# Value units of the heads' stretch in pairs behind the chunk between scores and turn, and one weight chunk moved behind the first pair of heads

## The chip, the core and the metric

The kernel runs on one core of a Trainium2 chip. The metric is the device time of one execution, in microseconds (us), as a median over repeated runs. The profile is that of one execution. TensorE is called PE (its weight loads PEld), VectorE DVE, ScalarE ACT, GpSimd POOL and SyncE SP. SP and POOL also issue DMAs, each from its own instruction stream.

## What is computed

One step of a decoder layer for a prompt of 272 tokens (16 learned ones ahead of 256) and for 8 samples with 4 new tokens each and 2048 past tokens in a paged cache. Two mixers read the same projection: sparse attention, in which an indexer picks the keys, and a causal pooling. Their outputs go through one output projection, and a layer norm and a gated MLP follow. Of the attention this matters here:

```python
def sparse_attend(q, k_sel, v_sel, valid):
    ...
    s = jnp.einsum('bqgrd,bqkgd->bqgrk', qg, k_sel).astype(jnp.float32) * (Dh ** -0.5)
    s = jnp.where(valid[:, :, None, None, :], s, -jnp.inf)
    p = jax.nn.softmax(s, axis=-1).astype(v_sel.dtype)
    o = jnp.einsum('bqgrk,bqkgd->bqgrd', p, v_sel)
```

It runs twice: for the prompt (8 heads, keys and values on the chip), and for the samples, whose values are pages of the cache and have to be loaded. The output projection over the concatenated mixers is `mix = jnp.einsum('bqm,md->bqd', jnp.concatenate([a, m], axis=-1), w_out)`. The kernel does its half over `m` (the pooling) while the attention is not done yet.

## The kernel before

The kernel is one long order written out by hand, engine by engine; semaphores join the engines. PE is the engine that everything else feeds. Weights come in chunks of 128x1024 fp32 (512 KB): SP loads one into `raw` (three slots), ACT copies it into `w_hi` (L1177), DVE makes the rest `w_lo` (L1614), and PE multiplies the chunk, 24 matmuls in fp32r (L521 to L523), into the four tiles of `G`. The split of chunk f+2 is in the program of ACT and DVE at the place at which PE has chunk f.

The stretch of this case is that of the **prompt's heads**. It holds five kinds of work on PE, and the names are used from here on:

- **chunk** f (58 to 73, `m_chunk`): the pooling half of the output projection. Four chunks make a slab; after a slab's last chunk (61, 65, 69, 73) DVE adds the residual `x_m` (`keep_m`, L1835), and SP loads the next `x_m` (`load_residual`) in the fills of chunks 63, 67 and 71.
- **scores** n (`prompt_scores`, L795): six matmuls of head n. DVE and ACT then make the softmax (`prompt_soft`: L1968, ACT's L1395, L1975).
- **turn** n (`prompt_turn`, L808 and L809): transposes head n's probabilities. It waits for the softmax, `pa_n`. ACT copies the result to `prob_t` (L1403).
- **apply** p (`prompt_apply`, L820 to L827): values of a pair of heads. ACT copies the result to `a_hi` (L1407, L1409), DVE makes `a_lo` (L1993, semaphore `pa_lo`), and the scores of the next pair wait for that, as both use bank 0 of `A`.
- **unit** w (8 to 31 in this stretch, `sample_apply`, L880): 16 matmuls of the samples' attention with four pages of values, 1 MB in all. It waits for its pages (`value_landed`). After every fourth unit (w % 4 == 3) ACT copies the sum to `o_sb` (`keep_sample`, L1357) and PE gathers it (**gather** b, `sample_gather`, L896, waits for `o_kept`).

The pages of even units are issued by SP, those of odd units by POOL (`load_value_unit`, L377 and the register loads ahead of it). There are five buffers of four pages, so that the load of unit u waits until unit u-5 is done:

```python
            if u >= 10:
                eng.wait_ge(v_used, u - 4)
```

POOL has nothing else to do there: it goes through the odd units one by one. SP has the loads of chunks and of `x_m` in the same stream: in fill i it issues the load of chunk f+3, which waits for the split of chunk f, then, at 63, 67 and 71, `x_m`, then the load of unit u+4 for every even unit u of this fill.

What stands between the steps of the heads is the table `FILL`, with 24 fills, six for each pair of heads. A fill is (chunk or None, units). PE runs it so:

```python
            for p in range(NH // 2):
                for h in range(2):
                    prompt_scores(2 * p + h)
                    fill(6 * p + 2 * h)
                    prompt_turn(2 * p + h)
                    fill(6 * p + 2 * h + 1)
                prompt_apply(p)
                fill(6 * p + 4)
                fill(6 * p + 5)
```

A gather is not in the table: PE does gather b in the fill after the one with unit 4b+3, behind that fill's chunk and ahead of its units.

Of the kernel before, what the change touches and what calls it, by code (L numbers as in the profile page):

```python
# [61 lines left out]
UO = PT + DB * (2 + DQ) - 2  # L62
PQ = ((14, 50, 64, 0), (64, 104, 168, 64), (168, 104, 272, 232))
TURN = ((58, (0, 1)), (59, (2, 3)), (60, (4, 5)), (61, (6, 7)), (62, ()))
FILL = {0: (63, (8,)), 1: (None, (9,)), 2: (64, (10,)), 3: (None, (11,)), 4: (None, (12,)), 5: (None, (13,)),
# [3 lines left out]

CENTRE = (range(1, KB), tuple(k for k in range(3, KB) if k != 7))  # L70
AFFINE = (4, 10, 14)
# [40 lines left out]
def layer(nc, xT, w_iq, w_ik, w_in, w_out, w_up, w_down, kT_cache, v_cache, ik_cache, pages,  # L112
# [132 lines left out]
    with ExitStack() as ctx:  # L245
# [153 lines left out]
        def _(sp):  # L399
# [80 lines left out]
            for i in range(3 * NH):  # L480
                f, units = FILL[i]
                if f is not None:
# [35 lines left out]
        def _(pe):  # L518
# [412 lines left out]
            def fill(i):  # L931

                f, units = FILL[i]
                done = [w for w in FILL[i - 1][1] if w % 4 == 3] if i else []
                if f is not None:
# [224 lines left out]
        def _(act):  # L1160
# [5 lines left out]
            def hi(n):  # L1166
                m = n + RING - 1
                if RING <= m < MO:
                    act.wait_ge(lo_done, m - RING + 1)
                    act.dma_start(raw[:, slot_of(m), 0:8 * IKW if IK0 <= m < Q0 else CK * CW],  # L1170
                                  weight_chunk(m)).then_inc(raw_in[slot_of(m)], 16)
                c = slot_of(n)
                width = 8 * IKW if IK0 <= n < Q0 else CK * CW
                act.wait_ge(raw_in[c], 16 * loads(n))
                if n >= RING:
                    act.wait_ge(chunk_used, n - RING + 1)
                act.activation(w_hi[:, c, 0:width], raw[:, c, 0:width], ACT.Copy).then_inc(hi_done, 1)  # L1177
# [181 lines left out]
            def keep_mix(g):  # L1359
                act.wait_ge(o_read, 5 * (g + 1))  # L1360
                act.wait_ge(s_rsum, 1)
                act.activation(o_mix[:, g, :], A[:, 3, 128 * g:128 * g + 128], ACT.Copy,
                               scale=stat[:, 16 + g:17 + g]).then_inc(mix_kept, 1)
# [18 lines left out]
            def fill(i):  # L1382
                f, units = FILL[i]
                if f is not None:
                    hi(f + 2)
                if i and 15 in FILL[i - 1][1]:
                    keep_mix(0)
                for w in units:
                    if w % 4 == 3:
                        keep_sample(w // 4)  # L1390
# [203 lines left out]
        def _(dve):  # L1594
# [384 lines left out]
            def fill(i):  # L1979
                f, _ = FILL[i]  # L1980
                if f is not None:
                    lo(f + 2)
                    if f % 4 == 1:
                        keep_m(SL_M + (f - MO) // 4, f)
# [366 lines left out]
```

## Time and profile before

| | us |
|---|---|
| median of 3 runs | 1316.54 |
| lowest and highest | 1315.35 to 1317.11 |
| span of the profiled execution | 1314.4 |
| busy PE / DVE / ACT / POOL | 1292.0 / 788.6 / 599.5 / 191.2 |
| heads' stretch, scores 0 to chunk 72 | 302.1 to 386.3 |

The span goes from the first to the last instruction of the profiled execution; the median lies 2.1 us above it, for what stands around it. A timeline row gives the start, the duration, the engine, the line, what is written from what, and in brackets the idle time before it. Matmuls are pipelined, so that the time a step takes on PE is the distance from its start to the start of the next step, and not its duration.

### The profile page before, as it was taken

How to read it: one execution, taken by the hardware profiler on the slowest of the kernel's cores; microseconds unless marked ns; L12 is line 12 of the kernel's file. 1: busy time of each engine (PE TensorE's matmuls, PEld its weight loads, DVE VectorE, ACT ScalarE, POOL GpSimd, SP SyncE). 2: the span in 40 equal slices, each digit the busy share in tenths (PEclk: the TensorE clock that was granted, in tenths of full speed). 3: DMA queues.
4: the chain of work that ended last, by engine and by line, in shares of the span. 5: the costliest groups of instructions: out<-in, count | busy, mean ns of one | idle time of the engine just before them, and what ended most of it. 6: DMA issues, size and time to landing. Idle time of an engine off the chain costs nothing.

```text
span 1314.4 us, 25332 instructions
## 1 busy us (share of the span) xinstructions
PE 1292.0 (98%) x9652; PEld 1206.4 (92%) x9652; DVE 788.6 (60%) x1302; ACT 599.5 (46%) x978; POOL 191.2 (15%) x305
## 2 busy tenths in 40 slices
PE   9999999999999999999999999999999999999995
PEld 9978777776669999999999999999999999999995
DVE  5658877774436898765565566556556545443434
ACT  5443322343334576654555455455455333333433
POOL 4510000013210130110010001001000500120203
PEclk9999999999999999999999999999999999999998
DMA  9878999989976555555555555555555655555552
GB/s 288 228 209 304 315 373 357 284 306 386 367 260 217 154 150 171 151 173 170 165 154 170 173 150 175 166 170 150 174 169 152 200 164 165 169 161 163 166 169 72
DMA packets 101020, 271.39 MB, mean 206 GB/s; under 512 B 13369, under 2 KB 23938, under 8 KB 100770
## 3 DMA queue, kind: packets, MB, share of 16 engines
q1 hardware_dynamic: 85010, 221.74, 54.7%
q10 hardware_dynamic: 8464, 28.88, 6.6%
q0 software_dynamic: 7424, 19.15, 4.1%
q8 instruction: 76, 1.25, 0.4%
q14 instruction: 46, 0.38, 0.1%
HBM read 264.54 MB, written 5.18 MB: 205 GB/s over the span
## 4 chain that ended last, share of the span: by engine, by line
PE 88%; issue 4%; DMA 2%; DVE 2%; POOLq 1%; ACT 1%; SPq 1%; POOL 0%; ACTq 0%; DVEq 0%
PE G L521 27%; PE G L522 26%; PE G L523 26%; PE A L880 2%; PE A L695 2%; DMA k_ring<-in_kT_cache 2%; POOLq L316 1%; PE A L795 1%; PE A L711 0%; POOL ik_a L1079 0%; DVE w_lo L1614 0%; PE A L808 0%; DMA ik_a<-in_ik_cache 0%; SPq L337 0%; PE A L622 0%
## 5 line engine op out<-in xcount | busy, mean ns | idle before, releaser
L1614 DVE TENSOR_TENSOR w_lo<-raw,w_hi 128x1024 fp32r<-128x1024 f32 (+1 forms) x352 | 434.1, 1233 | 381.7 <-ACT w_hi L1177 380.6
L1177 ACT ACTIVATE w_hi<-raw 128x1024 fp32r<-128x1024 f32 (+1 forms) x352 | 371.7, 1056 | 485.4 <-PE G L523 440.4
L521 PE MATMUL G<-x_hi,w_hi 128*128 128x290 f32 (+1 forms) x1664 | 499.8, 300 | 0.9 <-ACT k_t L1311 0.9
L522 PE MATMUL G<-x_lo,w_hi 128*128 128x290 f32 (+1 forms) x1664 | 494.3, 297 | 0.0
L523 PE MATMUL G<-x_hi,w_lo 128*128 128x290 f32 (+1 forms) x1664 | 491.3, 295 | 0.0
L521 PEld LDWEIGHTS G<-x_hi,w_hi 128*128 128x128 f32 x1664 | 312.2, 188 | 9.0 <-issue 7.6
L522 PEld LDWEIGHTS G<-x_lo,w_hi 128*128 128x128 f32 x1664 | 314.0, 189 | 0.2
L523 PEld LDWEIGHTS G<-x_hi,w_lo 128*128 128x128 f32 x1664 | 312.1, 188 | 0.0
L521 PE MATMUL G<-h_hi,w_hi 128*128 128x288 f32 x704 | 208.6, 296 | 0.0
L522 PE MATMUL G<-h_lo,w_hi 128*128 128x288 f32 x704 | 207.7, 295 | 0.0
L523 PE MATMUL G<-h_hi,w_lo 128*128 128x288 f32 x704 | 207.0, 294 | 0.0
L523 PEld LDWEIGHTS G<-h_hi,w_lo 128*128 128x128 f32 x704 | 132.6, 188 | 0.0
L522 PEld LDWEIGHTS G<-h_lo,w_hi 128*128 128x128 f32 x704 | 132.2, 188 | 0.1
L521 PEld LDWEIGHTS G<-h_hi,w_hi 128*128 128x128 f32 x704 | 131.9, 187 | 0.1
L2155 DVE SCALAR_TENSOR_TENSOR conv<-u_ext,cp_sb,conv 128x304 f32<-128x304 f32 x176 | 90.2, 533 | 38.5 <-ACT conv L1534 35.4
L1148 POOL COPY c_state<-u_ext 128x36 f32<-128x36 f32 x44 | 13.3, 303 | 371.4 <-ACT u_ext L1520 328.8
L1125 POOL COPY u_ext<-c_state 128x32 f32<-128x32 f32 x44 | 36.5, 860 | 167.5 <-DVE conv L2155 123.2
L521 PE MATMUL G<-y_hi,w_hi 128*128 128x292 f32 x192 | 57.4, 299 | 0.0
L522 PE MATMUL G<-y_lo,w_hi 128*128 128x292 f32 x192 | 56.9, 296 | 0.0
L523 PE MATMUL G<-y_hi,w_lo 128*128 128x292 f32 x192 | 56.8, 296 | 0.0
L1534 ACT ACTIVATE conv<-u_ext,cp_sb 128x304 f32<-128x304 f32 x88 | 51.4, 636 | 0.0
L521 PE MATMUL G<-m_hi,w_hi 128*128 128x290 f32 x128 | 40.3, 315 | 0.0
(355 smaller groups left out, 1364.2 us busy)
## 6 DMA issues: line engine op xcount, KB each, us to landing
raw<-in_w_up SPq DMA_DIRECT2D x176, 512.0 KB, 3.6
raw<-in_w_down SPq DMA_DIRECT2D x88, 512.0 KB, 3.6
k_ring<-in_kT_cache SPq DMA_DIRECT2D x128, 256.0 KB, 4.9
raw<-in_w_in ACTq DMA_DIRECT2D x48, 512.0 KB, 5.3
raw<-in_w_out SPq DMA_DIRECT2D x32, 512.0 KB, 5.9
v_ring_x<-in_v_cache SPq DMA_DIRECT2D x32, 256.0 KB, 5.2
v_ring_x<-in_v_cache POOLq DMA_DIRECT2D x28, 256.0 KB, 6.2
v_ring_p<-in_v_cache SPq DMA_DIRECT2D x20, 256.0 KB, 5.2
```

The source lines that it names most:

```text
L316: return nc.values_load_multi_w_load_instructions(pt_sb[0:1, first:first + UNIT], engines=[engine], min_val=0, max_val=NPHYS - 1)[1]
L521: pe.matmul(out, hi, xh, start=start, stop=False)
L522: pe.matmul(out, hi, xl, start=False, stop=False)
L523: return pe.matmul(out, lo, xh, start=False, stop=stop)
L695: mm = pe.matmul(A[32 * h:32 * h + 32, bank, :], q_pad[:, b, 2 * h:2 * h + 2, :], k_ring[:, slot:slot + UNIT, 128 * h:128 * h + 128], star ...
L880: mm = pe.matmul(A[32 * i:32 * i + 32, 2, :], p_tok[:, b // 4, b % 4, UNIT * u + i, :], value_slot(w, i), start=u == 0, stop=u == 3)
L1125: pool.tensor_copy(dst[:, :, :, 0:2], src).then_inc(ctx_put, 1)
L1148: pool.tensor_copy(dst, src[:, :, :, 0:2]).then_inc(tail_put, 1)
L1177: act.activation(w_hi[:, c, 0:width], raw[:, c, 0:width], ACT.Copy).then_inc(hi_done, 1)
L1534: act.activation(conv[:, j, 0:UO], u_ext[:, j, 0:UO], ACT.Identity, scale=cp_sb[:, t, 0:1], bias=cp_sb[:, t, 3:4]).then_inc(conv_a, 1)
L1614: dve.tensor_tensor(w_lo[:, c, 0:width], raw[:, c, 0:width], w_hi[:, c, 0:width].bitcast(f32), ALU.subtract).then_inc(lo_done, 1)
L2155: return dve.scalar_tensor_tensor(out=conv[:, j, 0:UO], in0=u_ext[:, j, w:w + UO], scalar=cp_sb[:, t, w:w + 1], in1=conv[:, j, 0:UO], op0= ...
```

## The change

Only the table changes. All four programs (PE, ACT, DVE, SP) read it. The order of POOL's loads stays.

```diff
-FILL = {0: (63, (8,)), 1: (None, (9,)), 2: (64, (10,)), 3: (None, (11,)), 4: (None, (12,)), 5: (None, (13,)),
-        6: (65, (14,)), 7: (None, (15,)), 8: (66, (16,)), 9: (None, (17,)), 10: (None, (18,)), 11: (67, (19,)),
-        12: (68, (20,)), 13: (None, (21,)), 14: (69, (22,)), 15: (None, (23,)), 16: (None, (24,)), 17: (None, (25,)),
-        18: (70, (26,)), 19: (None, (27,)), 20: (71, (28,)), 21: (None, (29, 30)), 22: (None, (31,)), 23: (None, ())}
+FILL = {0: (63, (8, 9)), 1: (None, ()), 2: (64, (10, 11)), 3: (None, (12, 13)), 4: (65, ()), 5: (None, ()),
+        6: (66, (14, 15)), 7: (None, ()), 8: (67, (16, 17)), 9: (None, (18,)), 10: (None, (19,)), 11: (None, ()),
+        12: (68, (20, 21)), 13: (None, ()), 14: (69, (22, 23)), 15: (None, (24,)), 16: (None, (25,)), 17: (None, ()),
+        18: (70, (26, 27)), 19: (None, ()), 20: (71, (28, 29)), 21: (None, (30, 31)), 22: (None, ()), 23: (None, ())}
```

With S for scores, C for chunk, T for turn, A for apply, u for unit and g for gather, the order on PE is this:

```
before  S0 C63 u8    T0 u9  S1 C64 u10     T1 u11         A0 g2 u12 u13
        S2 C65 u14   T2 u15 S3 C66 g3 u16  T3 u17         A1 u18 C67 u19
        S4 C68 g4 u20 T4 u21 S5 C69 u22    T5 u23         A2 g5 u24 u25
        S6 C70 u26   T6 u27 S7 C71 g6 u28  T7 u29 u30     A3 u31 g7       C72
after   S0 C63 u8 u9   T0    S1 C64 u10 u11 T1 g2 u12 u13 A0 C65
        S2 C66 u14 u15 T2 g3 S3 C67 u16 u17 T3 u18        A1 u19 g4
        S4 C68 u20 u21 T4    S5 C69 u22 u23 T5 g5 u24     A2 u25
        S6 C70 u26 u27 T6 g6 S7 C71 u28 u29 T7 u30 u31    A3 g7           C72
```

In SP's stream two things change their order: the load of chunk 69 stands ahead of that of unit 18 instead of behind it, and the load of chunk 70 with the `x_m` of slab 2 stands ahead of that of unit 20 instead of behind that of unit 22.

## Rows read from the trace of the kernel before

**Rows 1.** The page: span, and the chain that ended last, by engine.

```profile
span 1314.4 us, 25332 instructions
...
PE 88%; issue 4%; DMA 2%; DVE 2%; POOLq 1%; ACT 1%; SPq 1%; POOL 0%; ACTq 0%; DVEq 0%
```

**Rows 2.** Windows, the first ahead of the stretch: us, PE, PEld, DVE, ACT, POOL busy, PE clock, DMA share, GB/s.

```profile
240.00:250.00 10.00, 8.73 (x60) 6.41 (x59) 8.14 (x18) 1.06 (x1) 0.00 (x0) 1.00 0.95 334
...
310.00:312.00 2.00, 2.00 (x15) 1.90 (x14) 1.15 (x7) 0.00 (x0) 1.69 (x4) 1.00 1.06 408
...
362.00:364.00 2.00, 2.00 (x22) 1.14 (x24) 0.29 (x1) 0.66 (x2) 0.54 (x1) 1.00 0.93 292
```

**Rows 3.** PE's waits, whole run: in total, times, longest.

```profile
PE A L695 <- DMA k_ring<-in_kT_cache: 1.6, 2, 1.3
```

**Rows 4.** Timeline of PE, first pair: start, us, then the instruction.

```profile
302.13 1.23 PE L795 MATMUL A<-k_t,q_t 128*50 128x64 f32 x6
303.00 0.50 PE L521 MATMUL G<-m_hi,w_hi 128*128 128x290 f32 x1
...
306.50 1.06 PE L880 MATMUL A<-v_ring_x,p_tok 128*32 128x512 f32 x8
307.50 0.73 PE L808 MATMUL A<-ident,prob 50*64 50x50 f32 x5
...
308.48 0.63 PE L880 MATMUL A<-v_more_a,p_tok 128*32 128x512 f32 x3
...
316.81 0.46 PE L820 MATMUL A<-prob_t,v_tok 64*128 64x100 f32 x2
...
319.74 0.43 PE L896 MATMUL A<-o_sb,pick 128*32 128x128 f32 x8
319.99 0.60 PE L880 MATMUL A<-v_ring_p,p_tok 128*32 128x512 f32 x2
...
321.82 1.24 PE L795 MATMUL A<-k_t,q_t 128*50 128x64 f32 x6
```

**Rows 5.** Timeline of PE, end of the stretch: unit 31, gather 7, chunk 72.

```profile
383.97 1.06 PE L880 MATMUL A<-v_ring_p,p_tok 128*32 128x512 f32 x8
385.75 0.43 PE L896 MATMUL A<-o_sb,pick 128*32 128x128 f32 x8 [0.72 <-ACT o_sb L1357]
...
386.32 0.40 PE L521 MATMUL G<-m_hi,w_hi 128*128 128x290 f32 x1
```

**Rows 6.** Timelines of DVE (softmax 0, rest of apply 0) and ACT (`o_sb`).

```profile
306.48 0.73 DVE L1975 TENSOR_SCALAR prob<-prob,tiny 50x64 f32<-50x64 f32 x3
...
320.31 0.76 DVE L1993 TENSOR_TENSOR a_lo<-A,a_hi 128x308 fp32r<-128x308 f32 x2 [4.67 <-ACT a_hi L1407]
...
385.10 0.60 ACT L1357 ACTIVATE o_sb<-A 128x512 f32<-128x512 f32 x1 [0.36 <-PE A L880]
```

**Rows 7.** Timeline of POOL: it issues the pages of units 13, 29 and 31.

```profile
309.54 2.29 POOL L377 DMA_DIRECT2D v_ring_x<-in_v_cache  x4 [7.38 <-issue]
...
368.31 1.97 POOL L377 DMA_DIRECT2D v_more_a<-in_v_cache  x3 [5.74 <-issue]
...
372.62 2.29 POOL L377 DMA_DIRECT2D v_ring_p<-in_v_cache  x4 [1.81 <-issue]
```

**Rows 8.** Last pages of units 9, 13 and 31: issued when, and landing.

```profile
L377 POOL DMA_DIRECT2D v_more_b<-in_v_cache x1: 538/538/538, 298.0 to 298.0; - x1
...
DMA to landing us min/median/max: 8.8/8.8/8.8
...
L377 POOL DMA_DIRECT2D v_ring_x<-in_v_cache x2: 536/537/538, 310.7 to 311.3; - x2
...
DMA to landing us min/median/max: 6.3/7.2/8.0
...
L377 POOL DMA_DIRECT2D v_ring_p<-in_v_cache x4: 536/537/538, 372.6 to 374.4; - x4
...
DMA to landing us min/median/max: 6.0/6.4/8.3
```

## The prediction

> **What bounds the kernel now.** I read the page first: PE makes up 88% of the chain that ended last [rows 1], so a microsecond more or less on PE is one of the kernel, wherever PE has no idle time. Then the windows over the heads' stretch: PE is busy in all of each window there and its granted clock is 1.00, the upper level of 2.4 GHz [rows 2]. The same windows show the second thing that matters, the 16 DMA engines: their share is about 1.0 with some 400 GB/s for most of the stretch, and of the few places with room the one near 362 us matters below [rows 2]. So the stretch has two full resources, and PE is the one that ends it, because each load comes just early enough. Last I read the timelines for the price of each step, by the distance between starts, and for how early each page lands.
>
> **Prices of steps on PE** [rows 4]. Scores 0.87 us (302.13 to 303.00). Chunk 3.50. One unit alone 1.00 (306.50 to 307.50), since the step behind it starts only when the unit's last matmuls are through. Turn 0.98. Apply 2.93 (316.81 to 319.74). Gather 0.25. Two units in a row, 12 and 13, take 1.83 (319.99 to 321.82), not 2.00; taking a single one at 0.99 to 1.00, a unit followed by a unit costs 0.83 to 0.86, and putting one behind another gives back 0.13 to 0.17.
>
> **What is gained.** Before, three units are followed directly by a unit (12, 24, 29). After, ten are (8, 10, 12, 14, 16, 20, 22, 26, 28, 30). Seven more at 0.13 to 0.17 are 0.9 to 1.2 us; I take 0.95. The softmax has more cover: turn 0 comes 0.3 us after DVE's last step for it (306.48 + 0.73 = 307.21 against 307.50) [rows 4, 6], and the second unit adds 0.86 us of room at every turn. No turn waits today, so that gives no time.
>
> **What only changes place.** Gather 7 waits 0.72 us for `o_sb` today, as it stands right behind unit 31 (383.97 to 385.75 is 1.78 where a unit takes 1.00) [rows 5]; ACT's copy lies between [rows 6]. After, apply 3 stands between and covers it: -0.78. But gather 4 now stands right behind unit 19, where scores 4 and chunk 68 stood between: +0.78. Gathers 2, 3, 5 and 6 stand behind a turn (0.98 us) instead. The copy ends 1.73 us after its unit's start (385.70 against 383.97), and unit and turn together take 1.98, so they are covered. The two cancel.
>
> **What is lost on PE.** The scores of a new pair wait for `a_lo`, which is done 4.26 us after the apply's start (320.31 + 0.76 = 321.07 against 316.81) [rows 4, 6]. Before scores 6 stand apply 2 and two units today, some 5.0 us with the gather; after, apply 2 and unit 25, 2.93 + 1.00 = 3.93. Wait 0.33, with a signal's delay 0.4 us. Scores 2 have chunk 65 for cover (6.4 us), scores 4 unit 19 with its wait and the gather (5.0 us). Gathers 3, 4 and 6 now end ahead of scores, not of a unit. No such order stands in my rows; between nothing and the 0.57 that gather 7 with its eight matmuls more takes ahead of a chunk [rows 5] I take 0.35 us more for the three together. A turn directly followed by scores (twice), by a gather (four times) and a chunk behind an apply (once) aren't in the rows either; between -0.1 and +0.1 each I take 0. PE's part is then -0.95 + 0.4 + 0.35 = **-0.2 us**, between -0.8 and +0.6.
>
> **The moved chunk** is neutral in itself. Chunk 65's split stands in fill 0 in both orders. DVE now has the split of chunk 67 and the four adds of slab 1 between `a_lo` and softmax 2. The adds follow the chunk's tiles one by one, and softmax 2 waits for scores 2, 0.87 us behind the chunk, so they hardly hold it; if they do, the second unit's 0.86 us is the cover, and without it the turn would be late by the same. On SP chunk 69's load is moved ahead of unit 18's, and chunk 70's with four `x_m` loads ahead of unit 20's. They wait for splits of chunks 66 and 67 and the adds of slab 1, all done before units 13 and 15, which release these pages. I cost this at nothing. If a unit were held by them it would be by about the 2.3 us that POOL needs to issue four loads [rows 7], and these two units have a whole pair's work from issue to use.
>
> **The loads are the point.** The pages of unit u are asked for when unit u-5 is done. POOL needs 2.04 us from there to its first issue (unit 8 is over at 307.50, the issue is at 309.54) [rows 4, 7]. Today from the end of unit 8 to the start of unit 13 PE has 13.35 us of work (it starts 0.86 after 319.99, at 320.85). The last page is issued at 311.3 and takes 8.0 us [rows 8]: it lands at 319.3, 1.5 us early. After, unit 8 is over at 306.50 + 0.86 = 307.36, and the work up to unit 13 is u9 1.00, T0 0.98, S1 0.87, C64 3.50, u10 0.86, u11 1.00, T1 0.98, g2 0.25, u12 0.86 = 10.30 us, so that unit 13 could start at 317.66. Apply 0 no longer stands between the two units. The issue comes at 309.40. The engines are full (1.06 and 408 GB/s [rows 2]), so nothing lets these pages land sooner than 0.14 us before today's 319.3. Unit 13 then waits from 317.66 to 319.2: **+1.5 us**. Bounds: zero, if the landing stretches only because nobody needs it (nothing in the row says so), and 3.2 us, if unit 14's pages, whose issue by SP comes 1.1 us earlier, go in between: they are all in by 320.9 today. Unit 9, too, is pulled ahead, to 307.36; its last page lands at 298.0 + 8.8 = 306.8 [rows 8], so 0.5 us are left. Whatever is lost ahead of unit 13 is not lost again, since its landing is fixed.
>
> **Unit 31** has the same short lead. Today the end of unit 26 to unit 31 is 13.4 us; after it is u27 1.00, T6 0.98, g6 0.35, S7 0.87, C71 3.50, u28 0.86, u29 1.00, T7 0.98, u30 0.86 = 10.4 us, less 2.04 for POOL: 8.4 us from first issue to use. Today the last page lands 374.4 + 8.3 = 382.7, that is 10.0 us after the first issue at 372.62 [rows 7, 8]. With the same delay unit 31 would wait 1.7 us. I don't expect it: today unit 29's pages are issued at 368.31, 4.3 us ahead of unit 31's, and are still on their way. After, unit 24 stands before apply 2, so that unit 29's are issued 9.5 us ahead, partly into the room near 362 us [rows 2, 7]. From about 363 us on, units 27 to 31, chunks 73 to 75 and the residual (4 x 128 x 290 fp32) are 5 x 1.05 + 3 x 0.52 + 0.59 = 7.4 MB, at 400 GB/s over by 381.5, while unit 31 is used at about 383.3. The next shortest is unit 27: from unit 22's end u23 1.00, T5 0.98, g5 0.25, u24 1.00, A2 2.93, u25 1.00, the wait 0.4, S6 0.87, C70 3.50 and u26 0.86 are 12.8, less 2.04, or 10.7 us from first issue to use, where the two of rows 8 needed 9.8 and 10.0.
>
> **The Trainium skill** speaks against my stall. Its page "DMA: Bandwidth & Descriptors" (section "Anatomy of one DMA") gives about 2.0 us plus the bytes over 436 GB/s for one DMA of this path, which is 2.6 us for a page of 256 KB; by that unit 13's last page would be in at 313.9 and nothing waits. The row shows 8.0 us, so the trace disagrees here. The same page's section "Issuing engines are not separate DMA queues" says that DMAs of all issuing engines interleave on the same 16 engines, and with a share of 1.06 the trace agrees.
>
> **Sum.** -0.2 + 1.5 = +1.3 us on the profiled execution, 1314.4 to 1315.7. Behind chunk 72 PE goes on without a gap and all is relative to it. The median stands 2.1 us above the span: 1316.54 + 1.3 = **1317.9 us**. The clock keeps its level, I think: PE waits 1.3 us for a DMA in one place today [rows 3], around 245 us, and the granted clock of those 10 us is 1.00 all the same [rows 2]; the wait that I expect is hardly longer.
>
> **Rivals.** (A) The pages of unit 13 are there, because the landing tail of 8.0 us belongs to today's order. For it: the first page of the four took only 5.5 us. Against it: full engines. Time: only PE's part, 1316.3, by -0.2. Chance 0.17. (B) Slower side: both short leads bite. The last page takes as long after its issue as today at unit 31 as well, so +1.5 + 1.7 - 0.2 = +3.0, 1319.6. It decides from a landing of 8.4 us behind the first issue on, and passes 0.2% (2.6 us) where unit 31 loses 1.3 us. With it goes the case that unit 14's pages push unit 13's out to 320.9, which gives +2.9, 1319.4. Chance 0.25. (C) The pairs give more than I think, for instance because a turn or scores no longer has to wait for a unit's last matmuls in seven places and the orders not shown are cheap, and the pages come in time: 1316.54 - 0.8, or down to -1.2 with 0.17 per pair. Chance 0.06; it isn't over 0.2% either.
>
> **How the numbers follow.** Forecast 0.52, A 0.17, B 0.25, C 0.06. Over 0.2%, 2.6 us, is about what a measurement of this kernel can tell from no change. Faster by that needs something that isn't in these cases: 0.04. Slower: B, less its lower edge, plus the upper edge of my own case: 0.26. The rest, 0.70, is within. The range takes in A at 1316.3 and B up to 1320.0: 1316.0 to 1320.0.
>
> **What would show it.** PE's waits after: `L880 <- DMA v_ring_x` once, 1.5 us, near 318 us; `L896 <- ACT o_sb` once, 0.7, now near 346; `L795 <- DVE a_lo` 0.3 to 0.4 near 367; unit pairs 1.83 to 1.86 apart in ten places. From scores 0 to chunk 72 it should be 84.2 + 1.3 = 85.5 us. I am wrong if no unit waits for pages (A), or a second one does (B), or the stretch is longer by orders that the rows don't show.

## The result and the profile after

The changed kernel takes **1320.46 us** (11 runs, 1317.47 to 1326.94) where the kernel before takes 1315.98 us beside it (11 runs, 1315.09 to 1317.49): ratio 1.0032, 95% interval 1.0024 to 1.0041. It is slower by 0.3%, and its runs scatter over 9.5 us where those of before scatter over 2.4 us. The forecast was 1317.9 us, no measurable difference, with 1320.0 as the upper end. One run of the kernel before, beside four of the experiments, took 1397.12 us at a mean clock of 0.848; it was in a slower state of the chip and is in no comparison.

The page, and then PE's waits for the whole run (total, times, longest), which answer [rows 1] and [rows 3]:

```profile
span 1319.1 us, 25332 instructions
PE 90%; DMA 4%; DVE 2%; issue 1%; ACT 1%; SPq 1%; ACTq 0%; POOLq 0%; POOL 0%; DVEq 0%
```

```profile
PE A L880 <- DMA v_ring_x<-in_v_cache: 1.6, 1, 1.6
...
PE A L896 <- ACT o_sb L1357: 0.7, 1, 0.7
PE A L880 <- DMA v_ring_p<-in_v_cache: 0.6, 1, 0.6
...
PE A L795 <- DVE a_lo L1993: 0.3, 1, 0.3
```

The first row is unit 13, the second gather 4, the third unit 31, the last the scores of the fourth pair. Now the timeline of PE around the first pair of heads and around unit 31 (start, us, then the instruction; in brackets the idle time before it), which answers [rows 4, 5]:

```profile
306.29 1.06 PE L880 MATMUL A<-v_ring_x,p_tok 128*32 128x512 f32 x8
307.17 0.61 PE L880 MATMUL A<-v_more_a,p_tok 128*32 128x512 f32 x3
...
308.14 0.73 PE L808 MATMUL A<-ident,prob 50*64 50x50 f32 x5
...
308.81 0.31 PE L795 MATMUL A<-k_t,q_t 128*50 128x64 f32 x2
308.94 0.25 PE L809 MATMUL A<-ident,prob 104*64 104x104 f32 x1
...
309.75 0.50 PE L521 MATMUL G<-m_hi,w_hi 128*128 128x290 f32 x1
...
316.33 0.60 PE L880 MATMUL A<-v_ring_p,p_tok 128*32 128x512 f32 x2
...
318.98 1.07 PE L880 MATMUL A<-v_ring_x,p_tok 128*32 128x512 f32 x8 [1.61 <-DMA v_ring_x<-in_v_cache]
319.97 0.46 PE L820 MATMUL A<-prob_t,v_tok 64*128 64x100 f32 x2
...
324.57 0.61 PE L521 MATMUL G<-m_hi,w_hi 128*128 128x290 f32 x1
...
329.39 1.24 PE L795 MATMUL A<-k_t,q_t 128*50 128x64 f32 x6
...
384.83 1.06 PE L880 MATMUL A<-v_ring_x,p_tok 128*32 128x512 f32 x8
386.50 1.07 PE L880 MATMUL A<-v_ring_p,p_tok 128*32 128x512 f32 x8 [0.61 <-DMA v_ring_p<-in_v_cache]
```

And windows of 2 us (PE, PEld, DVE, ACT, POOL busy with counts, then the granted PE clock, the DMA engines' share and GB/s), which answer [rows 2]:

```profile
318.00:320.00 2.00, 1.02 (x9) 0.22 (x9) 0.00 (x0) 0.00 (x0) 0.54 (x1) 1.00 1.06 397
320.00:322.00 2.00, 2.00 (x10) 1.16 (x7) 0.00 (x0) 0.00 (x0) 1.62 (x4) 0.73 1.03 400
322.00:324.00 2.00, 2.00 (x5) 1.49 (x6) 0.00 (x0) 0.00 (x0) 0.52 (x1) 0.50 1.03 397
324.00:326.00 2.00, 2.00 (x8) 1.51 (x8) 0.76 (x2) 1.32 (x3) 0.00 (x0) 0.50 1.05 427
326.00:328.00 2.00, 2.00 (x11) 2.00 (x11) 1.68 (x3) 0.28 (x1) 0.00 (x0) 0.56 1.02 413
328.00:330.00 2.00, 2.00 (x15) 1.76 (x15) 1.25 (x3) 0.00 (x0) 0.00 (x0) 1.00 1.01 388
```

Those are the two things to see. PE stands still for 1.6 us because unit 13's pages are missing, and about 2 us after that the granted clock is 0.50, the lower level of 1.2 GHz, until almost 328 us, while PE is busy all the time. A window with 0.73 has 54% of its time at the lower level, one with 0.56 has 88%; with the two whole windows between them that is some 6.8 us. Apply 0 takes 4.60 us (319.97 to 324.57) instead of 2.93, chunk 65 takes 4.82 (324.57 to 329.39) instead of 3.50.

From scores 0 to chunk 72 the stretch takes 89.1 us (301.92 to 391.01) where it took 84.2: +4.9. From chunk 72 to the end both kernels take 928.1 us. So the whole difference of the spans lies in this stretch:

| part | us | how |
|---|---|---|
| new order on PE alone | -0.8 | 83.4 us with both late units' pages cut (`e8_small_both`), against 84.2 |
| unit 13 | +1.8 | 316.33 to 318.98 is 2.65, a paired unit takes 0.86 |
| unit 31 | +0.8 | 384.83 to 386.50 is 1.67 |
| lower clock in apply 0 and chunk 65 | +3.0 | 1.67 and 1.32 more than at the upper level |
| sum | +4.8 | measured +4.9 |

The other runs of the changed kernel have a time and a mean clock, but no profile. Five of the eleven have a mean clock of 0.995 or 0.996: they took 1317.47 to 1319.11 us, median 1318.32. Six have 0.989 to 0.993: they took 1320.46 to 1326.94 us. So the runs in which the clock kept its level all lie within the forecast's range, and those in which it fell all lie above it.

### The profile page after: what moved, and what is told of

It is laid out like the page before. It is cut to its first block, busy times and chain, and to the rows that moved or that the text cites. A ratio compares the mean times of both kernels' runs of the same rounds, so it can differ in the third digit from the quotient of the medians.

```text
span 1319.1 us, 25332 instructions
## 1 busy us (share of the span) xinstructions
PE 1295.3 (98%) x9652; PEld 1209.2 (92%) x9652; DVE 788.6 (60%) x1302; ACT 599.9 (45%) x978; POOL 190.8 (14%) x305
## 4 chain that ended last, share of the span: by engine, by line
PE 90%; DMA 4%; DVE 2%; issue 1%; ACT 1%; SPq 1%; ACTq 0%; POOLq 0%; POOL 0%; DVEq 0%
PE G L521 27%; PE G L522 27%; PE G L523 27%; PE A L880 2%; PE A L695 2%; DMA k_ring<-in_kT_cache 1%; DMA raw<-in_w_iq 1%; DVE w_lo L1614 1%; DMA v_ring_x<-in_v_cache 1%; DMA v_ring_p<-in_v_cache 1%; PE A L795 1%; ACT w_hi L1177 1%; PE A L711 0%; SPq L337 0%; PE A L622 0%
## 5 line engine op out<-in xcount | busy, mean ns | idle before, releaser
L522 PEld LDWEIGHTS G<-x_lo,w_hi 128*128 128x128 f32 x1664 | 314.1, 189 | 0.2
```

The source lines that it names most:

```text
L522: pe.matmul(out, hi, xl, start=False, stop=False)
```

## The experiments

Three theories were set against each other. **Gap**: missing pages leave PE idle, and this gap is what lowers the clock. **Order**: the row of turns, gathers, units and an apply without a chunk is too thin (short steps of small matmuls) and lowers the clock by itself. **Chunk**: the moved chunk and SP's changed order are at fault. The mean clock over a run is the sign of a fall: 0.994 and more is taken as a run without one, or with a short one (the end of the run, where PE is idle, is at the lower level in the kernel before too), and the profiled run of the changed kernel, with its 6.8 us at half clock, has 0.993. The sign is coarse, and it doesn't say where in the run the clock fell. No run of the kernel before in these comparisons (24, 32, 24 and 15 of them) was under 0.994.

Each kernel ran beside the kernel before, but in four groups on four chips: `e1` to `e4`; `e5`, `e6`, `e8` and `e9`; `e10` to `e13`; `e14`. The changed kernel was in none of the four. How often the clock falls can therefore be compared safely only within a group. In the second and fourth group no kernel had a wait for pages in its profiled stretch, and no run fell, so that these groups can't tell a kernel that never falls from a chip on which it would be rare.

| kernel | median us | ratio, 95% interval | stretch us | at 0.993 or less |
|---|---|---|---|---|
| changed | 1320.46 | 1.0032 (1.0024 to 1.0041) | 89.1 | 6 of 11 |
| `e1_filler` | 1319.95 | 1.0033 (1.0021 to 1.0044) | 89.0 | 2 of 6 |
| `e2_small13` | 1315.69 | 1.0007 (0.9995 to 1.0018) | 84.2 | 2 of 11 |
| `e3_13_behind_65` | 1317.74 | 1.0020 (1.0010 to 1.0030) | 84.3 | 4 of 12 |
| `e4_chunks_back` | 1324.29 | 1.0068 (1.0052 to 1.0085) | 86.8 | 4 of 6 |
| `e5_before_late13` | 1316.54 | 1.0007 (0.9998 to 1.0016) | 84.2 | 0 of 11 |
| `e8_small_both` | 1315.01 | 0.9996 (0.9987 to 1.0005) | 83.4 | 0 of 11 |
| `e6_both_behind` | 1316.56 | 1.0007 (0.9998 to 1.0016) | 84.4 | 0 of 11 |
| `e9_pairs_only` | 1316.26 | 1.0007 (0.9997 to 1.0016) | 84.1 | 0 of 11 |
| `e10_before_gap` | 1319.12 | 1.0026 (1.0012 to 1.0041) | 87.7 | 2 of 6 |
| `e11_fill_both` | 1319.52 | 1.0031 (1.0020 to 1.0042) | 87.2 | 0 of 7 |
| `e12_xm_later` | 1317.20 | 1.0010 (0.9999 to 1.0020) | 85.6 | 1 of 11 |
| `e13_before_xm_later` | 1316.63 | 1.0006 (0.9997 to 1.0015) | 84.2 | 0 of 11 |
| `e14_all_later` | 1316.55 | 1.0000 (0.9991 to 1.0009) | 83.5 | 0 of 11 |

The stretch is that of the one profiled run of each; a fall that isn't in this run is not in it.

**The gap filled with work.** The changed kernel, with this ahead of the wait of `sample_apply`:

```diff
+                if w == 13:
+                    for _ in range(8):
+                        pe.matmul(A[:, 0, 0:128], ones[:], ones[:], start=True, stop=True)
                 pe.wait_ge(value_landed(w), 16 * UNIT * value_turns(w))
```

> The changed kernel with eight matmuls on the constant tile of ones (128x128 by 128x128, about 0.21 us each by the start of the trace) ahead of unit 13's wait for its pages. The pages land no sooner. Gap theory (missing pages leave PE idle 1.6 us, and this gap with the thin work around it is what lowers the granted clock from 321 to 327 us): the idle time before unit 13 goes to about zero, unit 13 still starts near 318.9, but the granted clock stays at 1.00, apply 0 takes 2.93 instead of 4.60 and chunk 65 3.5 instead of 4.8; scores 0 to chunk 72 takes 86.1 us instead of 89.1, time about 1317.5, and little spread between runs. Order theory (the row of turn, gather, units and apply without a chunk lowers the clock, gap or no gap): clock falls all the same, stretch 89, time 1320 to 1321. Chunk theory (the loads of chunks moved ahead in SP's stream are at fault): no change against the changed kernel.

Unit 13 starts 3.00 us behind unit 12's start, 0.35 us later than without the filler, but PE works. Timeline of PE, and after it, of the same run, unit 31 and a window:

```profile
319.05 0.60 PE L883 MATMUL A<-v_ring_p,p_tok 128*32 128x512 f32 x2
...
320.02 2.05 PE L880 MATMUL A<-ones 128*128 128x128 f32 x16
322.05 1.06 PE L883 MATMUL A<-v_ring_x,p_tok 128*32 128x512 f32 x8
323.04 0.46 PE L820 MATMUL A<-prob_t,v_tok 64*128 64x100 f32 x2
...
325.98 0.40 PE L521 MATMUL G<-m_hi,w_hi 128*128 128x290 f32 x1
...
387.15 1.06 PE L883 MATMUL A<-v_ring_p,p_tok 128*32 128x512 f32 x8 [1.27 <-DMA v_ring_p<-in_v_cache]
```

```profile
388.00:390.00 2.00, 2.00 (x11) 1.01 (x7) 0.00 (x0) 0.60 (x1) 0.00 (x0) 0.80 0.03 10
```

Apply 0 is back at 2.94 us (323.04 to 325.98): with the gap filled the clock stays. But in the same run the clock falls at the second gap, unit 31's, here 1.27 us long. The expected 1317.5 us missed that: I had not counted unit 31's gap as one that can lower the clock. But the fall isn't what makes the median: four of the six runs have 0.995 or 0.996 and still took 1319.4 to 1320.0 us. In the profile the filler and the two late units cost 3.6 us without any fall: unit 13 takes 3.00 us and unit 31 2.33 us (384.82 to 387.15), where a paired unit takes 0.86. This run, the slowest of the six, doesn't decide between gap and order.

**Unit 13's pages cut, then both units' pages cut.** The changed kernel with

```diff
-                eng.dma_start(value_slot(u, i),
-                              v_cache[bass.ds(r, 1)].rearrange("a p n -> p (a n)")).then_inc(value_landed(u), 16)
+                cols = 128 if u == 13 else 512
+                eng.dma_start(value_slot(u, i)[:, 0:cols],
+                              v_cache[bass.ds(r, 1)].rearrange("a p n -> p (a n)")[:, 0:cols]).then_inc(value_landed(u), 16)
```

> The changed kernel, but of unit 13's four pages only the first 128 of 512 columns are loaded (0.26 MB instead of 1.05), so they land before PE asks for them. Left out: three quarters of unit 13's values. Everything else in the order is as in the changed kernel. Gap theory: no wait at unit 13 (it starts near 317.4), granted clock 1.00 throughout, stretch 89.1 - 1.6 - 3.0 = 84.5 us with the 0.6 us wait at unit 31 left, time about 1316.3. Order theory: the wait goes, but the clock falls behind the thin work: stretch about 87.5, time 1319. Chunk theory: a wait goes but units 18 or 20 or a chunk are late, time above 1318.

and the same with `u in (13, 31)`:

> The changed kernel, but of the pages of units 13 and 31 only the first 128 of 512 columns are loaded. Left out: three quarters of these two units' values. PE's order is exactly that of the changed kernel and neither unit waits. Gap theory: no run with a lowered clock (all 0.995 or 0.996), stretch 84.5 - 0.6 = 83.6 to 83.9 us, median 1315.3 to 1315.8, spread as before. Order theory: some runs with 0.993 and less go on as in the kernel with unit 13 cut alone (2 of 11 there), the slowest near 1320.

With unit 13 cut the median is 1315.69, but 2 of 11 runs still have a clock of 0.991, where the gap theory had expected none; unit 31's wait, 0.6 us in the profiled run, is still there, but where the clock fell in those two isn't on record. With both cut no run has, all but one lie between 1314.8 and 1316.2, and the order on PE is exactly that of the changed kernel. The order theory needed falls there; there were none, though in a group that has no fallen run at all. The stretch without missing pages is 83.4 us, 0.8 less than before.

**The late units moved, all work kept.** First only unit 13, `3: (None, (12,)), 4: (65, (13,))` in the changed table:

> The changed kernel with unit 13 moved behind apply 0 and chunk 65; all loads and all work are kept. From unit 8's end to unit 13 PE then has 6.4 us more of work, so its pages are there. Gap theory: no wait at unit 13, granted clock 1.00, one pair of units less (+0.14), stretch 84.6, time about 1316.4, that is no measurable difference from before. Order theory: nearly the same thin work stands between chunk 64 and chunk 65 (turn, gather, one unit, apply), so the clock still falls in some runs: 1318 to 1320. Chunk theory: 1320, since chunk 65 is still moved.

then also unit 31, `21: (None, (30,)), 22: (None, (31,))`:

> The changed kernel with unit 13 behind apply 0 and chunk 65, and unit 31 behind apply 3; all loads and all work kept. No unit waits for pages; the 0.7 us wait of gather 7 for o_sb is back behind unit 31, that of gather 4 stays. Gap theory: stretch 84.3 - 0.6 + 0.7 + 0.1 = 84.5, median 1316.3; lowered clocks nearly gone, as the longest wait left is 0.7 us. Order theory: 2 to 4 runs in 11 with 0.993 and less, median above 1317.

The stretches came out at 84.3 and 84.4 us. With unit 31 still early its wait was 0.5 us in the profiled run, and 4 of 12 runs had a fallen clock. That missed the gap theory's expectation: the ratio is 1.0020, slower than before, and falls in some runs are what the order theory had said. With both moved none had, and the time is that of before, as the gap theory had it. That agrees with the cut pages, with nothing left out. Whether the four fell behind unit 31's wait isn't seen, since the profiled run didn't fall; in other profiles this wait was up to 1.3 us.

**Chunks back.** The changed table with `4: (None, ())`, 65 in fill 6, 66 in 8, 67 in 11:

> Half of the change undone: pairs of units as in the changed kernel, chunks 65 to 67 back in their old fills 6, 8 and 11. Gap theory: unit 13's wait stays at 1.6 us; behind it come apply 0, a wait of about 1.3 us for a_lo ahead of scores 2 (the cover of chunk 65 is gone), and the clock falls at least as long; gather 4 gets its cover back by chunk 67 (-0.7). Stretch 89 to 91, time 1320 to 1323. Order theory: the same or worse, as chunk 65 no longer follows apply 0. Chunk theory: the loss goes with the move, so time about 1316 to 1317.

1324.29 us, the slowest of all and 1.3 us over what the gap theory had expected at most. The chunk theory had 1316 to 1317 and is out: without the moved chunk the harm is larger. Its profiled run is telling, because the clock did not fall in it. Timeline of PE and the window with the longer gap:

```profile
320.54 1.06 PE L880 MATMUL A<-v_ring_x,p_tok 128*32 128x512 f32 x8 [1.68 <-DMA v_ring_x<-in_v_cache]
325.85 1.23 PE L795 MATMUL A<-k_t,q_t 128*50 128x64 f32 x6 [1.31 <-DVE a_lo L1993]
```

```profile
318.00:320.00 2.00, 0.86 (x9) 0.00 (x0) 0.00 (x0) 0.24 (x1) 1.85 (x4) 1.00 1.04 382
```

Two gaps of 1.7 and 1.3 us, a clock of 1.00 up to 328 us, and a stretch of 86.8. In the other runs the mean clock is 0.989 to 0.994. So a fall doesn't follow every such gap, and one profile can't tell how often it does.

**Pairs without the moved chunk and without early units.** Chunks as before, units 12, 13, 24, 25, 30, 31 single:

```diff
+FILL = {0: (63, (8, 9)), 1: (None, ()), 2: (64, (10, 11)), 3: (None, (12,)), 4: (None, (13,)), 5: (None, ()),
+        6: (65, (14, 15)), 7: (None, ()), 8: (66, (16, 17)), 9: (None, (18,)), 10: (None, (19,)), 11: (67, ()),
+        12: (68, (20, 21)), 13: (None, ()), 14: (69, (22, 23)), 15: (None, (24,)), 16: (None, (25,)), 17: (None, ()),
+        18: (70, (26, 27)), 19: (None, ()), 20: (71, (28, 29)), 21: (None, (30,)), 22: (None, (31,)), 23: (None, ())}
```

> Pairs wherever the pages allow it, without the moved chunk: chunks in their old fills, units 12, 13, 24, 25, 30 and 31 single on both sides of an apply, all others of fills with a chunk in pairs. All loads and all work kept. PE's part against before: five pairs more (-0.65), scores directly behind a turn twice (-0.5), waits for a_lo ahead of scores 2 and 6 (+0.6), gathers ahead of scores (+0.3): -0.2 us; shortest way from first issue to use 10.7 us. Gap theory: no wait for pages, all runs at 0.995 or 0.996, median 1315.8, the same as before. Order theory: lowered clocks in some runs, median 1317 or more. Chunk theory: the same as before, 1316.

As expected, 1316.26 and no wait for pages: pairs as such do no harm. Two of its runs took 1319.1 and 1321.2 at a mean clock of 0.994; what they lost I don't know. `e10_before_gap` and `e11_fill_both` below have one such run each, 1323.4 and 1322.6.

**A gap in the kernel before.** To see whether a gap alone does it, the pages of unit 13 were made late in the old order. First with two extra readings of the page numbers:

```diff
+            for _ in range(2 if u == 13 else 0):
+                page_numbers(kind, UNIT * u)
             for i, r in enumerate(page_numbers(kind, UNIT * u)):
```

> The kernel before, its order untouched, but POOL reads the four page numbers of unit 13 two times more ahead of issuing its pages, some 3.3 us of delay by the 2.04 us that one such round and its way take. Nothing is left out. The pages should land near 322.6, 1.8 us after unit 13 is due. Gap theory (a wait for pages in this place costs its own length, and in part of the runs it brings the granted clock down for 3 us and more of lost time on top): wait of 1.5 to 2 us ahead of unit 13, median 1318 to 1320, wide spread, runs with a mean clock of 0.993 and less among them. Order theory (the thin work of the new order is what lowers the clock): the clock stays at 0.995 to 0.996 in all runs, median 1317.8, spread as before.

This missed: there was no wait at all. Pages of unit 13, issue and landing, first the first two, then the last:

```profile
L379 POOL DMA_DIRECT2D v_ring_x<-in_v_cache x2: 536/536/536, 312.3 to 312.9; - x2
...
DMA to landing us min/median/max: 4.4/4.7/5.0
...
L379 POOL DMA_DIRECT2D v_ring_x<-in_v_cache x1: 731/731/731, 314.1 to 314.1; - x1
...
DMA to landing us min/median/max: 6.7/6.7/6.7
```

Issued 2.8 us later (312.3 against 309.5), they took less time on the way: the last, issued at 314.1, was in at 320.8, where that of before, issued at 311.3, was in at 319.3. And PE needed it from 321.1 at the earliest, behind apply 0 and unit 12 (320.24 + 0.86). With five readings:

> The kernel before, its order untouched, with five extra readings of unit 13's page numbers by POOL ahead of issuing its pages (two extra readings put the issue 2.8 us later and made no wait). Nothing is left out. At 1.3 us a reading the issue comes near 316.2, the last page near 323, and PE should wait about 2 us ahead of unit 13, with apply 0, gather 2 and unit 12 ahead of the gap and unit 13, scores 2 and chunk 65 behind it. Gap theory (a gap of this length in this thin place is enough, whatever the order): runs with a mean clock of 0.993 and less turn up, median 1318 to 1320. Order theory (it takes the new order's row of thin work too): all runs at 0.995 or so, median 1318.0 at most, spread as before.

```profile
322.67 1.06 PE L882 MATMUL A<-v_ring_x,p_tok 128*32 128x512 f32 x8 [1.78 <-DMA v_ring_x<-in_v_cache]
```

```profile
322.00:324.00 2.00, 1.33 (x11) 0.44 (x12) 0.00 (x0) 0.00 (x0) 0.68 (x2) 1.00 0.90 299
324.00:326.00 2.00, 2.00 (x7) 1.73 (x8) 0.28 (x3) 0.00 (x0) 1.46 (x3) 0.50 1.00 377
326.00:328.00 2.00, 2.00 (x12) 2.00 (x12) 0.90 (x5) 1.00 (x5) 0.00 (x0) 0.64 1.03 416
```

1.8 us of missing pages in the old order, and the clock is at 0.50 less than 2 us later; the stretch is 87.7, of which 1.8 are the gap and the rest, 1.7, the clock. The median rose by 3.2 us, and 2 of 6 runs are at 0.993, where none of 24 of the kernel before and none of 11 of `e13_before_xm_later`, the old order without the gap, in the same group is under 0.994. The new order isn't needed for a fall.

**Both gaps filled.** As `e1_filler`, with six matmuls ahead of unit 31 as well:

> The changed kernel with eight matmuls on the ones ahead of unit 13's wait and six ahead of unit 31's. PE still gets to both units as late as before, but hardly idles. Gap theory: no lowered clock in any run; stretch about 86.3, median 1318.0 to 1318.6 with a spread like that of before. Order theory: part of the runs lowered as with the filler at unit 13 alone (2 of 6).

No run of seven at 0.993 or less; that part came as the gap theory says, in the group in which `e10_before_gap` fell in 2 of 6. The new order alone, with its gaps filled, didn't lower the clock; seven runs are few, and no run of the changed kernel stands beside them. The median, 1319.5, is a microsecond over what I expected, and the stretch 87.2 instead of 86.3. The stretch adds up: from unit 12 to 13 it takes 2.95 us (316.46 to 319.41) and from unit 30 to 31 2.53 (382.19 to 384.72), so 2.09 and 1.67 us more than a pair, and 83.4 + 2.09 + 1.67 = 87.2. At unit 13 part of that is filler that runs on behind the landing (311.2 + 7.8 = 319.0). At unit 31 it is the pages, in only at 376.6 + 8.0 = 384.6.

**What makes the pages late.** SP's stream, first with two residual loads later:

```diff
-                if f in (63, 67, 71):
-                    load_residual((f - 59) // 4)
+                if f == 67:
+                    load_residual(2)
                 for u in units:
                     if u + 4 < 32 and u % 2 == 0:
                         load_value_unit(sp, SPE, u + 4)
+                if i == 2:
+                    load_residual(1)
             for n in range(75, UP0 + RING):
                 load_chunk(n)
+                if n == 75:
+                    load_residual(3)
```

> The changed kernel with two residual loads later in SP's stream: that of slab 1 (0.6 MB) behind the pages of unit 14 instead of ahead of those of unit 12, that of slab 3 behind chunk 75 instead of behind chunk 74. All loads and all work kept; both are needed only 12 to 20 us later. They stood ahead of units 13's and 31's pages in the full engines, 0.6 MB at 400 GB/s is 1.5 us. Bandwidth theory (these pages land late because of the bytes ahead of them in 16 shared engines, not because of their late issue): unit 13's last page lands near 317.4, the waits of 1.6 and 0.6 us shrink to under 0.3, no lowered clocks, stretch 83.5 to 84.0, median 1315.2 to 1315.8, that is at or a little below before. Issue theory (it is the time from issue to landing that is fixed): no difference from the changed kernel.

> The kernel before with the same two residual loads later. PE waits for no page there, so both theories expect no difference: stretch 84.2, median 1316.0.

Half of it came: unit 13 waited 0.6 us instead of 1.6, its last page 6.7 us on its way instead of 7.8.

```profile
L377 POOL DMA_DIRECT2D v_ring_x<-in_v_cache x4: 536/536/536, 309.6 to 311.4; - x4
...
DMA to landing us min/median/max: 4.3/5.6/6.7
```

Unit 31 waited 1.2 instead of 0.6, so the stretch was 85.6 and the median 1317.20, both over what the bandwidth theory had. SP and POOL near unit 31 say why: the move didn't take the residual away from unit 31's pages, it put it closer, 0.8 us ahead of them where it was 3.7 us ahead (373.74 against 377.48) in the changed kernel:

```profile
372.81 1.94 SPq L467 DMA_DIRECT2D x_m<-in_xT  x4
```

```profile
373.63 2.29 POOL L377 DMA_DIRECT2D v_ring_p<-in_v_cache  x4 [4.88 <-issue]
```

In the kernel before the same move does nothing (stretch 84.2, 1316.63), as both theories said. Then with chunk 67 and the residual of slab 1 behind unit 14's pages, and that of slab 3 behind chunk 76:

```diff
-                if f is not None:
+                if f is not None and i != 2:
                     load_chunk(f + RING)
...
                 if i == 2:
+                    load_chunk(67)
                     load_residual(1)
...
-                if n == 75:
+                if n == 76:
                     load_residual(3)
```

> The changed kernel with three loads later in SP's stream: chunk 67 and the residual of slab 1 behind the pages of unit 14, and the residual of slab 3 behind chunk 76 (behind chunk 75 it was still issued right ahead of unit 31's pages). All loads and all work kept. Ahead of unit 13's last page there are then 1.1 MB less, ahead of unit 31's 0.6 MB less. Bandwidth theory: unit 13's last page lands near 317, no wait there; unit 31 waits under 0.4 us; PE's part of the change (stretch 83.4 where no page is missing) shows: stretch 83.4 to 83.8, no lowered clocks, median 1315.0 to 1315.6. Issue theory: waits as in the changed kernel, median 1318 and more. If chunk 67 becomes late for its split, a wait for w_lo ahead of chunk 67 shows instead.

PE's waits in the stretch, and unit 13's pages:

```profile
PE A L901 <- ACT o_sb L1362: 0.7, 1, 0.7
PE A L800 <- DVE a_lo L1998: 0.3, 1, 0.3
```

```profile
L377 POOL DMA_DIRECT2D v_ring_x<-in_v_cache x4: 538/538/538, 308.8 to 310.6; - x4
...
DMA to landing us min/median/max: 3.9/4.7/5.9
```

No wait for pages, no fallen clock in 11 runs, a stretch of 83.5 us as with cut pages. Unit 13's pages were issued at the same place in the order, and the last was on its way for 5.9 us; with 0.6 MB more ahead of it it took 6.7 (`e12_xm_later`), with 1.1 MB more 7.8 (the changed kernel). That is what the bandwidth theory says, and the issue theory said no difference. So the changed table can be had without its loss. Against the kernel before the ratio is 1.0000 (0.9991 to 1.0009), and the median lies 1 us above the expected 1315.0 to 1315.6: the 0.8 us of PE's part is under what eleven runs can show, and no version here beats the kernel before measurably.

## Why the prediction was wrong

- **What bounds it.** Right: PE ends the stretch, the rest of the kernel moved along unchanged (928.1 us in both), and the loads were the point.
- **Unit 13.** Right in place and cause, and nearly in size: it waited 1.6 us, and takes 1.8 us more than a unit in a pair, forecast 1.5. Forecast: PE ready at 317.66, last page at 319.2. Measured, in a run whose stretch starts 0.2 us earlier: unit 12 at 316.33, unit 13 at 318.98, its last page issued at 311.1 and 7.8 us on its way.

```profile
L377 POOL DMA_DIRECT2D v_ring_x<-in_v_cache x2: 536/536/536, 310.5 to 311.1; - x2
...
DMA to landing us min/median/max: 6.9/7.3/7.8
```

- **The granted clock: the step that failed.** The text took one wait of 1.3 us with a clock of 1.00 around it [rows 2, 3] as a sign that a wait of 1.5 us costs only itself. It cost 3.0 us more in the profiled run, and 6 of 11 runs have the mean clock of a fall; the five others are within the range. One profile with one harmless gap can't show that a gap is harmless: in `e4_chunks_back` a gap of 1.7 us did nothing in the profiled run either, and other runs of that kernel fell. `e10_before_gap` (1.8 us in the old order: falls) shows that such a gap is enough, and `e11_fill_both` (late units, PE busy: no falls in seven) speaks for it being needed. Open is what the falls of `e2_small13` and `e3_13_behind_65` followed, whose only waits in the profiled stretch were 0.3 to 0.7 us. What stands around the gap may matter too. The harmless one had a row of weight chunks ahead of it and eight small matmuls behind it. This one lay between a turn, a gather and two units on one side and an apply on the other. That this makes the difference is argued from the gaps of 0.9 to 1.5 us at the same matmuls of L695 that did no harm in any profile; these are also shorter than the 1.6 and 1.8 us, and it wasn't tried by itself. With the clock's 3.0 us added to it, the forecast's +1.3 would have been +4.3; measured by medians it is +4.5. That they meet so closely is partly luck: PE's part was 0.6 us too high, unit 13 0.3 and unit 31 0.8 too low.
- **Unit 31.** Forecast no wait, rival B 1.7 us, measured 0.6 us idle. The place was named, the arithmetic on bytes was too hopeful: the first page was issued at 377.48 and the last landed at 386.3, 8.8 us later. The sum had first issue and use 8.4 us apart, so issue at 374.9, and all in by 381.5, 6.6 us later; the 2.2 us between are 0.9 MB at 400 GB/s. The residual and one chunk had been issued in the 4 us ahead of these pages; with the residual behind them (`e14_all_later`) they landed within 8.2 us of their first issue at 372.12. The 0.6 us is from one run, in which PE had lost 3 us at half clock shortly before. In `e1_filler` and `e12_xm_later`, with the clock at its upper level up to there, the wait was 1.3 and 1.2 us, and in `e11_fill_both` the unit started 1.7 us later than in a pair, which is rival B's size. That fits the runs without a fall, whose median is 2.3 us over the kernel before; no profile of such a run of the changed kernel exists.
- **PE's part.** -0.8 us instead of -0.2 (`e8_small_both`). A pair takes 1.85 us (306.29 to 308.14), as said. Mis-sized was the cost of orders that the trace of before doesn't show: a turn followed directly by scores costs 1.61 for both (308.14 to 309.75), not 0.98 + 0.87, since the first scores run ahead of the turn's last matmul (308.81 and 308.94 in the timeline). Twice 0.24 us, taken as 0. The wait for `a_lo` was 0.31 us, forecast 0.4, and the 0.7 us for `o_sb` changed from gather 7 to gather 4 as said.
- **The moved chunk and SP's order** cost nothing by themselves, as said: `e8_small_both`, with both in place, is as fast as before. Without the move it is worse (`e4_chunks_back`).
- **The rivals.** None of them had a fall of the clock. B had the right sign and half of the right mechanism, both short leads biting; it reached 1319.6 (its sum, 1316.54 + 3.0, is 1319.5) without the clock.

The rule of the Trainium skill that the text weighed (page "DMA: Bandwidth & Descriptors", section "Anatomy of one DMA": a fixed 2 us and the bytes) did not hold here: the last page of unit 13 took 7.8 us, and 5.9 at most with 1.1 MB of other loads taken out of its way. The Trainium skill's page "TensorE: Matmul & The Clock Gate", section "HAM oscillation", says that waits for DMAs between short runs of matmuls bring the clock down again. The trace agrees in kind, though the page's example waits for 3 to 5 us and the gap here is 1.6 us, so that the page as it stands would not have forecast this fall. A fall of the clock should still have been a rival with a chance of its own.

## What to carry to other kernels

Moving consumers of a ring of buffers closer together shortens the time that each load has, by the work that was moved out from between them; sum that work for every buffer from release to use, and compare it with the slowest landing in the trace, not with the median. Where the engines are full, what is queued ahead of a load decides when it lands: look for loads that are needed late and issued early before touching the order on PE. And don't price a new gap on TensorE by its length alone: where only small matmuls stand around it, count what the next microseconds would cost at half clock (here 3.0 us for a gap of 1.6) as a case with a chance of its own, and expect the runs to scatter. How the length of the gap and what surrounds it share in that chance, these runs leave open.

## What the runs showed of the hardware

- A gap of 1.3 to 1.8 us between small matmuls was followed, in three of the profiled executions, by 3.4 us (`e10_before_gap`: 2 and 2 x 0.72) to 6.8 us (the changed kernel) at a granted clock of 0.50, while PE was busy. It began up to 2 us behind the gap's end (unit 13 starts at 318.98, the clock is still 1.00 until 320). In a fourth (`e4_chunks_back`, 1.7 us) nothing followed, nor in a fifth (`e12_xm_later`, 1.2 us).
- The same program falls in one execution and not in the next: by the mean clock 6 of 11, 4 of 12, 2 of 6. The scatter of the times (9.5 us against 2.4) is the first sign of it.
- Four page loads issued 2.8 us later had their last page in only 1.5 us later (320.8 against 319.3): 6.7 us on the way instead of 8.0.
- A page load of 256 KB took 7.8, 6.7 and 5.9 us from issue to landing in the same place of the order, with 0, 0.6 and 1.1 MB taken out from ahead of it.
